# A hybrid decoder layer on eight cores: the front stage re-ordered, and expert weights staged in quarter slots

### Which function is being tuned?

```python
h = rms_norm(x, norm_mix_g)
z_q, z_k, z_v, z_conv, z_mq, z_gate = split_combined(h @ w_in)
q, k, v = attention_qkv(z_q, z_k, z_v, pos, lw)          # 12 query heads, 4 K/V heads of 128, QK-norm, partial rotary
for g, (window, dilation) in enumerate(((128, 1), (512, 4), (2048, 16))):
    o, l = dilated_band_attention(q[:, :, g*4:(g+1)*4], k, v, window, dilation)
a = combine_dilated(outs, lses) @ w_attn_proj
c = conformer_tail(glu(z_conv), lw)                      # causal depthwise conv, width 31
m = memory_branch(z_mq, mem_k, mem_v, lw)                # cross-attention into 256 memory tokens
x1 = x + merge_branches(z_gate, a, c, m, w_out)
h2 = rms_norm(x1, norm_ffn_g)
gates = top_2_of_8_experts_in_the_top_1_of_4_groups(h2)
for e in range(32):                                      # 1024 -> 512 -> 1024
    hid = silu(h2 @ w_expert_gate[e]) * (h2 @ w_expert_up[e])
    y = y + gates[:, e:e+1] * (hid @ w_expert_down[e])
```

### Which lines change?

In the front stage x gets five buffers instead of three. The first x tile is now the first transfer on SyncE's queue, the constants are fetched in two groups with a semaphore each (the identity and the norm gain first, the head gains and the rotary table after the x tiles), and the constants of later stages are fetched in iteration 13 instead of at the start. The K and the V half of the projection weights are separate transfers, issued first on GpSimd's queue. The barrier of all engines after the constants is replaced by single waits. The twelve cache copies of the prompt's attention are issued in steps 0 to 11. The loads of the convolution state and of the memory rows are issued before the sample stage's work on SyncE's queue instead of behind it.

In the expert stage the four staging slots of 4096 elements per partition become sixteen of 1024, with one semaphore each, and a quarter is fetched when the quarter sixteen before it is cast. Eight quarters are cast in every unit, "b" or "o", three on ScalarE and five on VectorE; before, twelve were cast in a unit "b" (four and eight) and none in a unit "o". On GpSimd's queue the gather for unit s + 3 is issued before the scatter of unit s.

```diff
-        x_in = [line("x_in%d" % i, 16) for i in range(3)]
+        consts_in, gains_in, later_in = line("consts_in", 16), line("gains_in", 16), line("later_in", 16)
+        x_in = [line("x_in%d" % i, 16) for i in range(5)]
...
-        stg_in = [line("stg_in%d" % i, 16) for i in range(4)]
+        stg_in = [line("stg_in%d" % i, 16) for i in range(16)]
...
-        n1_x = [A.alloc([DM], F32) for _ in range(3)]
+        n1_x = [A.alloc([DM], F32) for _ in range(5)]
...
-        stg = [A.alloc([4096], F32) for _ in range(4)]
+        stg = [A.alloc([1024], F32) for _ in range(16)]
...
         def sp_consts(e):
-            for dst, src in [(ident_f, c_ident), (g_mix, norm_mix_g.rearrange("(p k) -> p k", k=8)), (gk, k_norm_g.partition_broadcast(128)),
-                             (gq, q_norm_g.partition_broadcast(128)), (cs, c_cs.rearrange("(t p) c -> p t c", p=128))]:
-                e.dma_start(out=dst, in_=src).then_inc(consts_in.sem, 16)
-                at.mark(consts_in, "consts")
+            for ti in range(5):
+                e.dma_start(out=n1_x[ti], in_=xin[ti * 128:(ti + 1) * 128, :]).then_inc(x_in[ti].sem, 16)
+                at.mark(x_in[ti], "n1 x", ti)
+                if ti == 0:
+                    for dst, src in [(ident_f, c_ident), (g_mix, norm_mix_g.rearrange("(p k) -> p k", k=8))]:
+                        e.dma_start(out=dst, in_=src).then_inc(consts_in.sem, 16)
+                        at.mark(consts_in, "ident")
+            for dst, src in [(gk, k_norm_g.partition_broadcast(128)), (cs, c_cs.rearrange("(t p) c -> p t c", p=128)),
+                             (gq, q_norm_g.partition_broadcast(128))]:
+                e.dma_start(out=dst, in_=src).then_inc(gains_in.sem, 16)
+                at.mark(gains_in, "gains")
...
+        def pool_weights(e):
+            e.dma_start(out=wkv1[:, :, 0:512], in_=w_in[:, 1536:2048].rearrange("(p k) f -> p k f", k=8)).then_inc(w0_in.sem, 16)
+            at.mark(w0_in, "wkv1 k")
+            e.dma_start(out=wkv1[:, :, 512:1024], in_=w_in[:, 2048:2560].rearrange("(p k) f -> p k f", k=8)).then_inc(w1_in.sem, 16)
+            at.mark(w1_in, "wkv1 v")
...
         def sp_front(e):
             for it in range(1, 20):
-                ti = it + 2
-                if 3 <= ti < 17:
+                ti = it + 4
+                if 5 <= ti < 17:
                     t0, rows = TT[ti]
-                    e.wait_ge(act_done.sem, at["n1 sq", ti - 3])
-                    e.wait_ge(dve_done.sem, at["n1 xn", ti - 3])
-                    e.dma_start(out=n1_x[ti % 3][0:rows, :], in_=xin[t0:t0 + rows, :]).then_inc(x_in[ti % 3].sem, 16)
-                    at.mark(x_in[ti % 3], "n1 x", ti)
+                    e.wait_ge(act_done.sem, at["n1 sq", ti - 5])
+                    e.wait_ge(dve_done.sem, at["n1 xn", ti - 5])
+                    e.dma_start(out=n1_x[ti % 5][0:rows, :], in_=xin[t0:t0 + rows, :]).then_inc(x_in[ti % 5].sem, 16)
+                    at.mark(x_in[ti % 5], "n1 x", ti)
+                if it == 13:
+                    sp_later(e)
...
                     if ti == 0:
-                        e.wait_ge(w0_in.sem, at["wkv1",])
+                        e.wait_ge(w0_in.sem, at["wkv1 k",])
...
+                    if ti == 0:
+                        e.wait_ge(w1_in.sem, at["wkv1 v",])
...
-                if n >= 4:
-                    act_copy(e, n - 4)
+                if n < 12:
+                    act_copy(e, n)
...
-        def sp_glu(e):
+        def sp_glu_in(e):
             for bt in range(4):
                 e.dma_start(out=stc[0:120, bt, :], in_=state_conv[4 * bt:4 * bt + 4].rearrange("b i c -> (b i) c")).then_inc(stc_in[bt].sem, 16)
                 at.mark(stc_in[bt], "stc", bt)
             for ti in range(2):
                 e.dma_start(out=n3_x[ti], in_=mem[ti * 128:(ti + 1) * 128, :]).then_inc(x_in[ti].sem, 16)
                 at.mark(x_in[ti], "n3 x", ti)
+
+        def sp_glu(e):
...
+        def sp_stage_part(e, n, q):
+
+            b, j = n // 3, n % 3
+            sl = (n * 4 + q) % 16
+            src = w_of[j][b].rearrange("(p k) f -> p (k f)", k=8 if j < 2 else 4)
+            e.dma_start(out=stg[sl], in_=src[:, q * 1024:(q + 1) * 1024]).then_inc(stg_in[sl].sem, 16)
+            at.mark(stg_in[sl], "stg", n, q)
+
         def sp_stage_piece(e, n):
 
-            b, j = n // 3, n % 3
-            sl = n % 4
-            src = w_of[j][b].rearrange("(p k) f -> p (k f)", k=8 if j < 2 else 4)
-            e.dma_start(out=stg[sl], in_=src).then_inc(stg_in[sl].sem, 16)
-            at.mark(stg_in[sl], "stg", n)
+            for q in range(4):
+                sp_stage_part(e, n, q)
...
             for s, (kind, u, c) in enumerate(UNITS):
-                pool_scatter(e, s)
                 if s + 3 < len(UNITS):
                     pool_gather(e, s + 3)
+                pool_scatter(e, s)
...
                     wg_, wu_, wd_ = wgb[u % 2], wub[u % 2], wdb[u % 2]
-                    e.wait_ge(act_done.sem, at["cast", u * 3, 3])
-                    if u == 0:
-                        e.wait_ge(act_done.sem, at["cast", 1, 3])
-                    else:
-                        e.wait_ge(dve_done.sem, at["cast", u * 3 + 1, 3])
+                    wait_cast(e, u * 3)
+                    wait_cast(e, u * 3 + 1)
...
-                    if kind == "b" and u + 1 < NEXP:
-                        act_cast(e, (u + 1) * 3, c)
+                    if c < 3:
+                        n, q = (3 + 2 * s, 1 + 2 * c) if c < 2 else (4 + 2 * s, 1)
+                        if n < NEXP * 3:
+                            act_cast(e, n, q)
...
+        def cast_on(n, q):
+
+            return "act" if n < 3 or q == 1 or (q == 3 and n % 2 == 1) else "dve"
+
+        def wait_cast(e, n):
+
+            for who, ln in (("act", act_done), ("dve", dve_done)):
+                mine = [q for q in range(4) if cast_on(n, q) == who]
+                if mine:
+                    e.wait_ge(ln.sem, at["cast", n, mine[-1]])
+
         def act_cast(e, n, q):
 
-            if q == 0:
-                e.wait_ge(stg_in[n % 4].sem, at["stg", n])
-            e.activation(out=wflat(n % 3, (n // 3) % 2)[:, q * 1024:(q + 1) * 1024], in_=stg[n % 4][:, q * 1024:(q + 1) * 1024], func=AF.Copy).then_inc(act_done.sem, 1)
+            sl = (n * 4 + q) % 16
+            e.wait_ge(stg_in[sl].sem, at["stg", n, q])
+            e.activation(out=wflat(n % 3, (n // 3) % 2)[:, q * 1024:(q + 1) * 1024], in_=stg[sl], func=AF.Copy).then_inc(act_done.sem, 1)
             at.mark(act_done, "cast", n, q)
...
-                    if kind == "b" and u + 1 < NEXP:
-                        dve_cast(e, (u + 1) * 3 + 1, c)
+                    dve_cast(e, 3 + 2 * s + c // 2, 2 * (c % 2))
...
-                    if kind == "b" and u + 1 < NEXP:
-                        dve_cast(e, (u + 1) * 3 + 2, tt * 2 + 1)
+                    if tt == 0:
+                        dve_cast(e, 4 + 2 * s, 3)
...
         def sp_moe(e):
             for n in range(4, NEXP * 3):
-                p = n - 4
-                if p % 3 == 0 or p < 3:
-                    e.wait_ge(act_done.sem, at["cast", p, 3])
-                else:
-                    e.wait_ge(dve_done.sem, at["cast", p, 3])
-                sp_stage_piece(e, n)
+                for q in range(4):
+                    ln = act_done if cast_on(n - 4, q) == "act" else dve_done
+                    e.wait_ge(ln.sem, at["cast", n - 4, q])
+                    sp_stage_part(e, n, q)
...
         @block.tensor
         def _(e):
-            stage_end(pe_done, "pe", 0)
-            stage_begin(e, 0)
+            e.wait_ge(consts_in.sem, at["ident",])
+            e.wait_ge(dve_done.sem, at["ident_b",])
...
         @block.sync
         def _(e):
             sp_consts(e)
-            sp_first(e)
-            sp_later(e)
             sp_front(e)
             stage_begin(e, 1)
             stores_landed(e, kwp_out + vwp_out, 1)
+            sp_glu_in(e)
             sp_samp(e)
             sp_glu(e)
```

More of the change, by code:

```diff
@@ L576, in dve_consts, with dve_gains @@
         def dve_consts(e):
-            e.wait_ge(consts_in.sem, at["consts",])
+            e.wait_ge(consts_in.sem, at["ident",])
             e.tensor_copy(out=ident_b, in_=ident_f).then_inc(dve_done.sem, 1)
-            at.mark(dve_done)
+            at.mark(dve_done, "ident_b")
+        def dve_gains(e):
+            e.wait_ge(gains_in.sem, at["gains",])
             e.tensor_scalar(out=gq, in0=gq, scalar1=SQ128, scalar2=None, op0=ALU.mult).then_inc(dve_done.sem, 1)
@@ L582, in dve_consts @@
             e.tensor_scalar(out=gk, in0=gk, scalar1=SQ128, scalar2=None, op0=ALU.mult).then_inc(dve_done.sem, 1)
[L583 removed]
+            at.mark(dve_done, "gains scaled")
+        def pool_weights(e):
[3 more added lines that the diff above has]
+            at.mark(w1_in, "wkv1 v")
         def pool_consts(e):
@@ L590, in pool_consts @@
             e.memset(neghalf, -0.5).then_inc(pool_done.sem, 1)
```

(57 more changed lines are left out.)

16 lines of the change are left out of this document (2 added, 14 removed).

### What did one profiled run look like?

The page is one execution under the profiler, slowest core; times in us unless marked ns, Lnnn a source line. Parts: engine busy times, 40 slices in busy tenths (PEclk is TensorE's granted clock), DMA queues, the critical chain, the costliest instruction groups (busy, mean ns, idle before and its releaser), DMA issues.

```text
span 2910.5 us, 36239 instructions; the slowest of 8 cores (2852.1 to 2910.5 us)
## 1 busy us (share of the span) xinstructions
PE 1700.1 (58%) x11729; PEld 1071.2 (37%) x11848; DVE 1420.9 (49%) x2343; ACT 714.1 (25%) x1181; POOL 594.4 (20%) x743
## 2 busy tenths in 40 slices
PE   3566777714623322644499998265767666776730
PEld 1233444412322221232244455254545444554520
DVE  2444555511399997845544455642333333443433
ACT  1322222200122210222222222232333332333310
POOL 1221111100123321220000011132333333334300
PEclk9877888856855555956699998587878888888875
DMA  6331499997499994668498866267657775786758
GB/s 137 98 99 29 69 165 164 164 161 148 85 159 160 157 169 79 136 121 150 108 175 165 163 202 213 91 209 253 229 194 254 259 265 199 258 316 216 265 191 301
DMA packets 133599, 507.41 MB, mean 174 GB/s; under 512 B 41619, under 2 KB 84755, under 8 KB 118809
## 3 DMA queue, kind: packets, MB, share of 16 engines
q1 hardware_dynamic: 41833, 271.40, 26.9%
q10 hardware_dynamic: 4976, 143.46, 24.4%
q0 software_dynamic: 86608, 90.24, 18.9%
HBM read 637.42 MB, written 216.66 MB: 293 GB/s over the span
## 4 chain that ended last, share of the span: by engine, by line
PE 34%; DVE 25%; DMA 18%; another core or an unknown queue 8%; issue 6%; POOL 4%; ACT 3%; SPq 1%; DVEq 1%; ACTq 0%; POOLq 0%
DVE arena L1394 11%; DMA arena<-h2s,arena 10%; PE psum L1852 6%; PE psum L2360 5%; PE psum L933 4%; PE psum L1859 3%; PE psum L2334 3%; DMA arena<-xin 3%; PE psum L2338 2%; DMA arena<-yks 2%; DVE arena L1783 2%; DVE arena L1090 2%; POOL arena L1058 1%; PE psum L1939 1%
## 5 line engine op out<-in xcount | busy, mean ns | idle before, releaser
L1394 DVE SCALAR_TENSOR_TENSOR arena<-arena 128x2048 f32<-128x2048 f32 (+1 forms) x240 | 316.3, 1318 | 26.5 <-DVE arena L1394 1.8
L2360 PE MATMUL psum<-arena 128*128 128x512 bf16 x720 | 212.8, 460 | 104.5 <-DVE arena L2414 53.8
L2426 DVE TENSOR_TENSOR arena<-psum,arena 128x256 bf16<-128x256 f32 x192 | 80.7, 423 | 341.5 <-ACT arena L2389 245.0
L2272 POOL DMA_INDIRECT yks<-arena x96 | 105.3, 1097 | 543.0 <-ACT arena L2399 242.8
L2334 PE MATMUL psum<-arena 128*128 128x256 bf16 x1536 | 200.9, 274 | 0.9 <-DVE arena L2376 0.9
L2338 PE MATMUL psum<-arena 128*128 128x256 bf16 x1536 | 200.8, 274 | 0.0
L1852 PE MATMUL psum<-arena 128*128 128x512 bf16 (+1 forms) x936 | 189.4, 343 | 11.1 <-ACT arena L1429 9.0
L933 PE MATMUL psum<-arena 128*128 128x384 bf16 (+1 forms) x544 | 137.0, 424 | 97.4 <-DVE arena L1090 97.4
L2309 PE MATMUL psum<-arena 128*128 128x128 bf16 x768 | 84.9, 258 | 184.4 <-DMA arena<-h2s,arena 104.3
L1541 PE MATMUL psum<-arena 128*128 128x128 bf16 x448 | 59.9, 302 | 226.0 <-DMA arena<-cache_k 207.2
L2414 DVE CAST arena<-arena 128x1024 bf16<-128x1024 f32 x248 | 171.3, 701 | 39.8 <-DMA arena<-w_ed 20.5
(11 more groups left out here) (331 smaller groups left out, 3009.9 us busy)
## 6 DMA issues: line engine op xcount, KB each, us to landing
arena<-w_eg SPq DMA_DIRECT2D x32, 2048.0 KB
arena<-w_eu SPq DMA_DIRECT2D x32, 2048.0 KB
arena<-w_ed SPq DMA_DIRECT2D x32, 2048.0 KB
kws<-cache_k ACTq DMA_DIRECT2D x16, 4088.0 KB, 28.8
vws<-cache_v ACTq DMA_DIRECT2D x16, 4088.0 KB, 28.7
arena<-xin SPq DMA_DIRECT2D x32, 512.0 KB, 6.6
arena<-yks SPq DMA_DIRECT2D x32, 512.0 KB, 8.7
arena<-cache_k POOLq DMA_DIRECT2D x16, 512.0 KB, 13.4
```

The costliest lines, as they stand in the source:

```text
L1394: e.scalar_tensor_tensor(out=dst, in0=src, scalar=convw[:, j, i:i + 1], in1=dst, op0=ALU.mult, op1=ALU.add).then_inc(dve_done.sem, 1)
L2272: e.indirect_dma_start(out=yks, out_offset=bass.IndirectOffsetOnAxis(ap=sidx[:, tt, c:c + 1], axis=0), in_=res[s % 2][:, tt, :], in_offset ...
L2360: ins = e.matmul(out=bank(3 + i % 3), lhsT=hid[s % 2][:, c, tt * 128:(tt + 1) * 128], rhs=wd_[:, c, half * 512:(half + 1) * 512], start=(c ...
```

### What were the times without the change?

| | before |
|---|---|
| time, median of 3 runs (lowest to highest) | 2975.05 us (2940.02 to 3075.58) |
| time of the profiled execution | 2912.16 us |
| its span, slowest core (all cores) | 2910.5 us (2852.1 to 2910.5) |
| mean granted TensorE clock, core 0 | 0.770 |
| PE busy, share of the span | 58% |
| VectorE busy, share of the span | 49% |
| ScalarE busy, share of the span | 25% |
| bytes moved by the core's DMA engines | 507.41 MB, mean 174 GB/s |

### Did it help?

The kernel now needs 9.3% less time.

| | before | after |
|---|---|---|
| executions that the ratio uses | 2883.03 to 2914.1 us (7) | 2630.37 and 2634.49 us (2) |
| median of all 10 executions | 2910.34 us | 2747.26 us |
| ratio after/before, 95% interval | | 0.9071 (0.9009 to 0.9133) |
| span of core 0, granted clock | 2910.5 us, 0.770 | 2598.8 us, 0.804 |
| expert stage of core 0 | 911 us | 698 us |

The kernel became 9.3% faster by this ratio, some 270 us. In eight of the ten executions after (2719.47 to 2844.25 us), and in the profiled one (2757.55 us), cores of one die (0 to 3 are one, 4 to 7 the other) ran longer at a lower granted clock than the rest, and the ratio leaves those executions out.

A forecast was written before the change was run, and what follows sets the result against it. The prediction held that no engine is full over the whole span, so waits bound the kernel stage by stage. Its terms, 40 + 80 + 80 = 200 us off 2975 us, gave about 2775 us, range 2690 to 2870 us.

The forecast's parts named there:

- The start of the front stage: Front stage, second fetch of x (27.25 us while weights load): only 10 us credited, since the projection weights still have to arrive.
- The waits for x tiles: Front stage, about a dozen tiles each waiting some 3.58 us for a fetch: five buffers should hide most, about 30 us.
- the 40 us of the sum: Front stage: the 10 us credited for the start and about 30 us for the x tile waits, together 40 us.
- the fetch term: Front stage: about 30 us from five x buffers hiding most of the tiles' waits for fetches.
- The gap between attention and the GLU stage: Between attention and GLU, a 93.26 us transfer wait: cache copies started four steps sooner use idle DMA time, 80 us gained.
- the loads of attention: Attention: the rest of the 93 us beyond the 80 may come back as slower loads of V and query weights.
- the 120 us expected ahead of the experts: Stages before the experts: 40 us in the front stage and 80 us between attention and GLU.
- The expert stage: Expert stage: 55 us from gathered rows and 25 us from casts of the down weights, 80 us together.
- Its remedy for the rows: Expert stage: gathers issued a unit earlier and bulk loads spread over all units cut the 75.5 us row wait by 55 us.
- Its rival: Early copies delay the first attention loads, most of 93 us returns, expert units wait for other transfers: about 2950 us; no separate chance.
- The base: Whole kernel: the time before the change was taken as 2975 us, from which the 200 us were subtracted.

### Why was the prediction right in direction and too small?

The prediction forecast 2775 us (2690 to 2870), 200 us less than 2975 us. Measured were 2630 and 2634 us, below the range, a ratio of 0.9071 where 0.933 was forecast; the median of all ten executions after, 2747.26 us, lies inside it.

**The main cause of the outcome** is in the expert stage, which fell from 864-911 us to 698-736 us on six of the eight cores. The overflow loads and row gathers that GpSimd issues consist of very small packets, and the DMA engines served them one for one with the long packets of the weight staging (436 against 436 packets in 16 us, 14.6 KB against 4 bytes). They landed late, and PE waited 247 to 256 us for overflow weights on cores 4 to 7, and on core 0 104.3 us for rows, besides 80.1 us of row transposes that were issued one by one. The DMA engines meanwhile fell idle (DMA share 0.67); that the casts behind PE held the staging slots full is argued from the program, not measured. Loading the overflow weights once instead of sixteen times, with all else as before, took the kernel to 0.9568 of its time and the stage to 739-766 us on all cores. Short packets alone brought the stage to 701-714 us on four cores and to 812-837 us on the four others, where the transposes were slow. The change has short packets, earlier gathers and even casting, and the DMA share became 0.94. No one of the three carries it alone: with long packets put back into the changed kernel the stage took 703 to 746 us, so the earlier gathers and the even casting together reach most of the gain without short packets.

**The start of the front stage: 10 us credited, none gained.** The first K projection began at 51 instead of 40 us, because VectorE now waits 37.64 us for the second group of constants (head gains and rotary table) with the rows of the first tile ready.

**The waits for x tiles: 30 us expected, about 59 us gained.** From the first K projection to the last it now takes 109 us instead of 168 us (50.6 to 159.9 and 40.1 to 208.6 us). With the lost start this gives 49 us at the beginning of attention, for the 40 us of the sum. Two things make up the 59 us. In the chain before, ten tiles waited 3.43 to 5.05 us each for their fetch, 38.7 us in all, and in the chain after from 50 to 165 us there is no such wait; PE saw it as waits of its K transposes for ScalarE's cast (67.1 us before, 31.5 us after). The other part is the clock, for which the prediction had no term: PE's busy time for the same matmuls fell from 100.08 to 78.27 us, at a granted clock of 0.98 instead of 0.81. So the fetch term was sized about right, and that this part of the sum came out near 40 us is luck: the clock made up for the start.

**The gap between attention and the GLU stage: 80 us expected, 49 us gained.** The copies did move into the idle stretch, and the wait of 93 us shrank to 9.9 us. Attention kept its length (364 and 367 us). The rest was given back one step further on, as a new wait of 27.9 us for the GLU's projection weights, and not, as the prediction had it, in the loads of attention. In the kernel with only the change ahead of the expert stage that wait was 26.6 us and the kernel took 0.9612 of its time. So the 120 us expected ahead of the experts became 98 us, but the two terms missed in opposite directions, and their sum came closer than they did.

**The expert stage: 80 us expected, 213 us gained on core 0 and 147 to 181 us on cores 1, 4, 5, 6 and 7.** This is the step that failed. The prediction priced only the waits that PE's list named, 75.5 us for rows and 68.8 us for casts, on core 0 from 2040 us on. Core 0 also had 80.1 us of slow row transposes, which the list calls "issue", and the chain's waits for an unknown queue; both were left out. On core 5 the loss had another name, 255.9 us for overflow weights, which the prediction did not look at. Its remedy for the rows was right and sized too small: with only the gathers issued earlier, core 0's wait for rows fell from 104.3 to 9.5 us, its slow transposes went too, and its stage fell by 121 us, for 55 us expected. What it did not see is the cost of the overflow loads, which almost no bytes betray. Its rival, that the expert units would then wait for other transfers, did not happen: the wait for overflow weights was at most 6.2 us after, and it came back (88.5 us on core 5) when the long packets were put back.

**A further part came from the clock.** On core 0 PE's busy time in the expert stage fell from 630.49 to 585.88 us for the same matmuls. Before, a down projection that followed 11 us of slow transposes took 6.11 us, with the granted clock at 0.56 (from 2062 to 2068 us), thus mostly at the lower of its two levels (1.2 GHz); the next took 3.40 us at 1.00 (from 2077.5 to 2080.5 us), 2.4 GHz:

```profile
2062.00:2068.00 6.00, 6.00 (x18) 2.15 (x16) 2.95 (x5) 1.91 (x3) 1.24 (x1) 0.56 0.70 208
2077.50:2080.50 3.00, 3.00 (x15) 1.35 (x15) 1.66 (x4) 1.64 (x3) 0.00 (x0) 1.00 1.06 359
```

The stage's mean granted clock went from 0.83 to 0.93 when the waits went. The prediction had no such term; it is worth up to 45 us on core 0 (630.49 - 585.88) and nothing on core 5 (592.47 and 597.38 us), whose PE was not slowed in this way before.

**The base.** The 200 us were taken off 2975.05 us, the median of three executions. The seven executions before that the ratio uses lie at 2883 to 2914 us (median 2905.58 us), so of the miss of some 143 us about 70 us are the base and not the mechanism; the profiled execution's 2912.16 us, known at the time, was the better one. The other 73 us are the gain, 273 us instead of 200. It is less than core 0's own 312 us, since the time is that of the slowest core, in both executions after core 1, whose expert stage gained 161 us in the profiled ones.

What stays open: why row transposes are issued one by one while GpSimd issues its overflow transfers. With fifteen of the sixteen overflow loads left out, at most 6.6 us of it remained on any core, so it hangs on those loads. But the two coinciding is not enough: on core 0 after the change the transposes of 1991.29 us took 1.15 us in the middle of such a load, and with long packets put back into the changed kernel at most 2.5 us of it was seen. No run shows what holds the instructions up. Open too is why it takes the cores of one die and not of the other: cores 0 to 3 before, cores 4 to 7 with the part ahead of the experts, the short packets, the even casting or the earlier gathers alone, and cores 2 and 3 after the change (108.7 and 135.2 us, with stages of 836 and 858 us). Only one execution after the change was profiled, so how often these slow transposes remain is not known.

### What carries over to other kernels?

Where an indirect DMA shares the engines with bulk loads, price it in packets, not bytes: count the packets of both queues in a stretch, and if they come one for one, shorten the bulk transfers' packets, issue the small transfers earlier, or leave out those that carry nothing; here leaving them out gave the most of the single steps in the expert stage (4.3%, next to 2.5 to 3.1%). Look at more than one core before pricing a wait, since the same loss may stand under another name there, and add up all of an engine's idle time, not only the lines that have a clear releaser. Parts of a change that each remove part of the same wait do not add: test them one at a time, and expect the next transfer in line (here the GLU weights and the second group of constants) to become the new wait.

### What did the runs show of the hardware?

- The packets of two DMA queues with work came nearly one for one, however unequal in size: 436 and 436 in 16 us at 14.6 KB and 4 bytes (core 5 before), 839 and 777 in 10 us at 3.6 KB and 4 bytes (core 0 after). With no staging traffic, GpSimd's queue passed 1024 such packets in 12 us (core 0 before, 2108 to 2120 us), 85 per microsecond, hardly more than beside the short packets.
- Indirect loads whose packets carry 4 bytes still cost much time: leaving out fifteen of sixteen gave 4.3% of the kernel's.
- Staging with 3.6 KB packets lost no bandwidth that could be seen: the expert stage of core 0 ran at 306 GB/s with them, and at 296 GB/s with the long ones and the rest of the change.
- A down projection of 128x512 matmuls took 6.11 us at a granted clock of 0.56 and 3.40 us at 1.00 (core 0 before), so slow transposes and waits cost PE time behind them too.
